# SSD stage of a hybrid decoder layer: exponentials, chunk evictions and the dt bank placed anew

## The edit

TensorE's list: the segment products of chunks 1 and 2 move from the end of tile T to behind the first two `chunk_in` of the next tile, that of chunk 0 to the end of the tile. ScalarE's list: the exponentials go with them, the four z SiLUs stand together, and the Ln and Exp of the norm follow behind them. VectorE's list: the evictions of `chunk_in` come ahead of the taps, and the product with the decays is a function of its own, `dve_mt`. The product for dt uses bank 5, which it shares with `b_y`, in place of bank 4.

```diff
--- before.py
+++ after.py
@@ -632,7 +632,7 @@
     b_cb = bank(3)[:, 320:434]
     b_yt = bank_bf(3)[:, 0:2 * TM].rearrange("p (b c) -> p b c", c=TM)
     b_sg, b_y, b_yo, b_gn = (bank(4), bank(7)), bank(5), bank(6), bank(7)
-    b_dt = bank(4)
+    b_dt = bank(5)
     Sg = lambda g: S[:, g * 512:(g + 1) * 512]
     hsl = lambda g: slice(8 * g, 8 * g + 8)
     cblk9 = lambda g, j: 16 + g if j == 0 else 20 + g if j == 1 else 4 * g + j - 2
@@ -772,7 +772,7 @@
 
     def pe_dt(tt):
         xm_ready(tt)
-        pe.wait_ge(a_e, 6 * tt)
+        pe.wait_ge(v_ytk, 3 * (tt - 1))
         for k in range(16):
             i_ = pe.h.matmul(out=b_dt[0:32, 0:TM], lhsT=Wdt[:, k, :], rhs=xm[:, k, XH + TM * tt:XH + TM * (tt + 1)], start=k == 0,
                              stop=k == 15)
@@ -835,6 +835,8 @@
         pe.wait_ge(v_mt, C + 1)
         pe.wait_ge(g_xdt, C + 1)
         pe.wait_ge(v_ytk, C)
+        pe.wait_ge(v_tk, min(T + 2, 3))
+        pe.wait_ge(a_dcb, min(T + 2, 3))
         for h in range(8):
             pe.h.matmul(out=b_y[0:114, h * 64:(h + 1) * 64], lhsT=MT[C % 2][0:114, h, :], rhs=Xdt[C % 2][0:114, h * 64:(h + 1) * 64],
                         start=True, stop=True)
@@ -877,9 +879,11 @@
             U(0)
             if chunks:
                 pe_chunk_in(T - 1, 0)
+                pe_seg(T - 1, 1)
             U(1)
             if chunks:
                 pe_chunk_in(T - 1, 1)
+                pe_seg(T - 1, 2)
             U(2)
             if T < 3:
                 pe_tk(T)
@@ -907,18 +911,14 @@
             U(7)
             if chunks:
                 pe_chunk_state(T - 1, 2)
-            if T < 12:
-                pe_seg(T, 0)
             U(8)
             if chunks:
                 pe_yt(T - 1, 0)
-            if T < 12:
-                pe_seg(T, 1)
             U(9)
             if chunks:
                 pe_yt(T - 1, 1)
             if T < 12:
-                pe_seg(T, 2)
+                pe_seg(T, 0)
 
     def act_tapm(T, j):
         g, n = T // 3, 6 * T + j
@@ -1011,18 +1011,24 @@
                 act_sbf(T - 1, 0)
             if P:
                 act_tapm(T, 0)
+            if chunks:
+                act_seg(T - 1, 1)
+            if P:
                 act_tapm(T, 1)
+            if chunks:
+                act_seg(T - 1, 2)
+            if P:
                 act_silum(T, 0)
                 act_tapm(T, 2)
                 act_silum(T, 1)
+            if T < 3:
+                act_decb(T)
             if T >= 2:
                 act_gsq(T - 2, 0)
                 act_gsq(T - 2, 1)
             if P:
                 act_tapm(T, 3)
                 act_silum(T, 2)
-            if T < 3:
-                act_decb(T)
             if chunks:
                 act_sbf(T - 1, 1)
             if T >= 2:
@@ -1039,16 +1045,14 @@
                 act_zsilu(T, 0)
                 act_silum(T, 5)
                 act_zsilu(T, 1)
+                act_zsilu(T, 2)
+                act_zsilu(T, 3)
+            if chunks and T % 3 and T < 12:
+                act_sbf(T, 0)
             if T >= 2:
                 act_rg(T - 2)
             if P:
                 act_seg(T, 0)
-                act_zsilu(T, 2)
-                act_seg(T, 1)
-                act_zsilu(T, 3)
-                act_seg(T, 2)
-            if chunks and T % 3 and T < 12:
-                act_sbf(T, 0)
 
     def dve_tapm(T, j):
         g, n = T // 3, 6 * T + j
@@ -1067,6 +1071,9 @@
         ve.wait_ge(p_ss, C - 1)
         ve.wait_ge(g_xw, C - 1)
         ve.h.tensor_copy(out=XB[C % 2][0:114, :], in_=b_tr[0:114, :]).then_inc(v_xb.sem, 1)
+
+    def dve_mt(T, c):
+        C = 3 * T + c
         ve.wait_ge(v_cbm, C + 1)
         ve.wait_ge(a_e, 2 * C + 2)
         ve.h.tensor_tensor(out=MT[C % 2][0:114, :, :], in0=Eb[C % 3][0:114, :, :],
@@ -1146,14 +1153,17 @@
             if T < 3:
                 dve_dtm(T)
                 dve_wm(T)
+            if chunks:
+                dve_chunk_in(T - 1, 0)
             if P:
                 dve_tapm(T, 0)
             if chunks:
-                dve_chunk_in(T - 1, 0)
+                dve_mt(T - 1, 0)
+                dve_chunk_in(T - 1, 1)
             if P:
                 dve_tapm(T, 1)
             if chunks:
-                dve_chunk_in(T - 1, 1)
+                dve_mt(T - 1, 1)
             if T < 2:
                 dve_xm(T + 1, range(0, 3))
             if P:
@@ -1169,6 +1179,7 @@
                 dve_tapm(T, 3)
             if chunks:
                 dve_chunk_in(T - 1, 2)
+                dve_mt(T - 1, 2)
             if T < 2:
                 dve_xm(T + 1, range(5, 7))
             if P:
```

## The program it belongs to

```python
xbc = silu(causal_dwconv(xbc, conv_w, conv_b))          # 4 taps
dt  = softplus(dt_raw + dt_bias)
a_cs = cumsum(dt * a)                                   # in each chunk
decay_in = exp(where(tril, seg(a_cs), -inf))            # seg: a_cs[l] - a_cs[s]
cb = einsum('bclgn,bcsgn->bgcls', Cc, Bc)
y_diag = einsum('bgecls,bcsgep->bclgep', cb[:, :, None] * decay_in, X)
states = einsum('bclgn,bgecl,bclgep->bcgepn', Bc, exp(a_cs[..., -1:] - a_cs), X)
# scan: h = h * exp(a_cs[..., -1]) + states;  y_off = (Cc . h) * exp(a_cs)
y = (y_diag + y_off + d_skip * xs) * silu(z)
y_ssm = rmsnorm(y by group) * ssm_norm_g
```

## Where the time went without the edit

| what | value |
|---|---|
| time, median of 3 | 3884.24 us (3875.59 to 3921.16) |
| the profiled execution | 3875.44 us, its span 3874.4 us |
| spans of the 8 cores | 3849.9 to 3874.4 us |
| mean granted TensorE clock | 0.939 to 0.949 |
| busy, of the span | PE 85%, DVE 51%, ACT 38%, POOL 25% |
| PE matmul, line 805 (units of this stage) | 1920 matmuls, 326.2 us busy |

### Profiler output for the unedited kernel

The page is one execution under the profiler, slowest core; times in us unless marked ns, Lnnn a source line. Parts: engine busy times, 40 slices in busy tenths (PEclk is TensorE's granted clock), DMA queues, the critical chain, the costliest instruction groups (busy, mean ns, idle before and its releaser), DMA issues.

```text
span 3874.4 us, 57702 instructions; the slowest of 8 cores (3849.9 to 3874.4 us)
## 1 busy us (share of the span) xinstructions
PE 3310.3 (85%) x19536; PEld 1840.4 (48%) x19536; DVE 1986.0 (51%) x2997; ACT 1472.1 (38%) x2333; POOL 978.3 (25%) x1016
## 2 busy tenths in 40 slices
PE   0598999999999885678887988898999999999976
PEld 0244444444444433345554554465655646555322
DVE  0465677666666654466676765113443434334124
ACT  1444555555555543355554455112211202112621
POOL 0003333333333321544453354102000000000013
PEclk9999999999999997789998998899999999999999
DMA  9312333322333413432021310454435434344233
GB/s 183 113 47 78 89 94 95 98 83 87 90 95 107 123 66 75 107 59 42 14 55 40 55 34 2 96 110 86 71 63 88 78 72 77 62 86 75 51 76 87
DMA packets 105207, 301.27 MB, mean 78 GB/s; under 512 B 12408, under 2 KB 56536, under 8 KB 101720
## 3 DMA queue, kind: packets, MB, share of 16 engines
q0 software_dynamic: 33952, 140.33, 20.4%
q1 hardware_dynamic: 70968, 157.24, 13.9%
HBM read 429.45 MB, written 8.39 MB: 113 GB/s over the span
## 4 chain that ended last, share of the span: by engine, by line
PE 66%; DVE 9%; issue 8%; ACT 7%; DMA 7%; POOL 2%; DVEq 1%; SPq 0%; ACTq 0%; POOLq 0%
PE psum L473 19%; PE psum L1684 16%; PE psum L1695 8%; PE psum L1601 6%; DMA arena<-xT 4%; PE psum L1861 3%; PE psum L805 3%; DMA arena<-x_rows 2%; PE psum L1337 2%; PE psum L488 2%; DVE arena L1059 2%; PE psum L412 1%; PE psum L499 1%; PE psum L1313 1%; DVE arena L543 1%
## 5 line engine op out<-in xcount | busy, mean ns | idle before, releaser
L473 PE MATMUL psum<-arena 128*128 128x483 bf16 x4800 | 1085.3, 380 | 4.9 <-DVE arena L318 4.9
L543 DVE SCALAR_TENSOR_TENSOR arena<-psum,arena 128x480 f32<-128x480 f32 x900 | 641.2, 712 | 392.1 <-ACT arena L513 361.9
L473 PEld LDWEIGHTS psum<-arena 128*128 128x128 bf16 x4800 | 474.0, 101 | 509.2 <-issue 64.8
L1684 PE MATMUL psum<-arena 128*128 128x344 bf16 x4224 | 626.8, 310 | 12.5 <-DVE arena L1757 12.5
L1684 PEld LDWEIGHTS psum<-arena 128*128 128x128 bf16 x4224 | 411.5, 97 | 227.6 <-issue 20.4
L513 ACT ACTIVATE arena<-psum,arena 128x480 f32<-128x480 f32 x300 | 224.6, 749 | 519.9 <-PE psum L473 519.9
L805 PE MATMUL psum<-arena 128*128 128x345 bf16 (+1 forms) x1920 | 326.2, 327 | 9.8 <-DVE arena L1059 8.1
L1695 PE MATMUL psum<-arena 128*128 128x512 bf16 x1408 | 317.7, 386 | 10.5 <-DVE arena L1766 5.7
L1714 ACT ACTIVATE arena<-psum,arena 128x1026 f32<-128x1026 f32 x88 | 106.2, 1207 | 567.0 <-PE psum L1684 567.0
L1735 DVE SCALAR_TENSOR_TENSOR arena<-psum,arena 128x1026 f32<-128x1026 f32 x88 | 113.2, 1286 | 337.0 <-ACT arena L1714 337.0
L805 PEld LDWEIGHTS psum<-arena 128*128 128x128 bf16 x1920 | 194.7, 103 | 119.1 <-issue 13.1
(11 more groups left out here) (216 smaller groups left out, 3933.0 us busy)
## 6 DMA issues: line engine op xcount, KB each, us to landing
arena<-x_rows SPq DMA_DIRECT2D x120, 484.0 KB
arena<-xT SPq DMA_DIRECT2D x240, 241.5 KB, 4.2
arena<-w_up POOLq DMA_DIRECT2D x88, 512.0 KB, 6.1
arena<-w_down POOLq DMA_DIRECT2D x32, 704.0 KB, 6.0
arena<-w_ssd POOLq DMA_DIRECT2D x40, 512.0 KB, 9.1
arena<-w_out POOLq DMA_DIRECT2D x16, 1024.0 KB, 8.8
arena<-w_qk POOLq DMA_DIRECT2D x20, 512.0 KB, 5.1
arena<-xT SPq DMA_DIRECT2D x48, 171.0 KB, 2.3
```

Of the source, the lines that this page charges most:

```text
L473: i_ = pe.h.matmul(out=ps_pj[c % 4][:, 0:NC], lhsT=Wp[:, i, k, :], rhs=xn[ti % 3][:, k, :], start=k == 0, stop=k == 15)
L543: ve.h.scalar_tensor_tensor(out=acc1[c % 4][:, :], in0=ps_pj[c % 4][:, k:k + TL], scalar=cw[:, cblk, k:k + 1], in1=acc1[c % 4][:, :], op0= ...
L1684: i_ = pe.h.matmul(out=bank(F % 2 * 3 + tt)[:, 0:344], lhsT=wup[F % 5][:, k, :], rhs=xn2[:, k, 342 * tt:342 * tt + 344], start=k == 0, sto ...
```

## A guess before measuring

TensorE was taken to bound the SSD stage, every wait of it moving the end. Per tile +8.0 +1.7 -5.2 -2.0 = +2.5 us, over ten tiles about +25 us; predicted 3906 us, between 3884 and 3930.

## On the chip

The edit cost 1.3% of the run time.

The changed kernel took 3926.4 us, the median of 4 runs (3924.18 to 3938.98). Against the kernel before, the ratio is 1.0126, 95% interval 1.0084 to 1.0169: slower by 1.3%, about 49 us on 3884. The profiled execution took 3924.18 us. All eight cores are long and even, 3904.2 to 3923.1 us, at a mean granted clock of 0.935 to 0.938. Many later runs of both kernels fell into a slower state of the chip, in which the cores of one die or of both have a lower clock; every ratio here leaves them out.

What follows compares the result with a forecast made beforehand.

Steps and rivals of the forecast that it cites:

- its own sum of +25 us: SSD stage: +8.0 +1.7 -5.2 -2.0 = +2.5 us per tile, over the ten tiles (2 to 11) with the norm.
- forecast 9.7: End of a tile: the later norm adds about 8.0 us of TensorE idling plus 1.7 us at the low clock.
- forecast 7.2: SSD stage, per tile: 5.2 us of TensorE waits removed, plus about 2 us from fewer units at the low clock.
- 5.2 us of waits: TensorE, per tile: 2.35 us before chunk 1's transposes, 2.05 us for the Ln, about 0.8 us of small waits, all gone.
- 2.0 us of clock: Units behind the removed waits take 2.48 us instead of 4.16, though not everywhere: on average about 2 us per tile.
- 8.0 us of waiting: TensorE idles before the second output transposes for Ln, Exp, scaling and sums: at least 7.0, about 8.0 us with SiLU and state copy.
- 1.7 us of clock: The unit behind TensorE's new long wait probably starts at the low clock: 1.7 us more per tile.
- the 3.52 read from before: VectorE's scaling for the norm, a link of the added chain, taken as 3.52 us from the profile before.
- In the first three tiles ... I take these as even.: First three tiles: dt no longer waits for the exponentials, but chunk products wait for dt's evictions; no net change.
- ScalarE drops four table loads per tile, off the path.: ScalarE in the SSD stage: four table loads fewer per tile, not on the path that sets the time.

Runs made afterwards that it cites:

- The second measurement: The changed kernel as it is, measured again against the kernel before, beside the run with the norm put back on the same chip: ratio 1.0099 (1.0070 to 1.0128).

## Afterwards

### Why the prediction named the cause and missed the size

**The main cause.** The changed kernel is slower because the norm's Ln and Exp moved behind the last z SiLU. From there a chain hangs on the end of every tile: 2.44 us from the table load to VectorE's start, 2.03 us of scaling, 1.05 us for the first sums, and only then TensorE's second output transposes. TensorE waited 70.0 us there, 6.3 to 6.9 us in each of ten tiles. With these two instructions alone put back and everything else of the change kept, the wait fell to 14.7 us and the ratio to the kernel before from 1.0099 to 0.9916: 71 us. So all the rest of the change is a gain of 0.8%, about 33 us (0.9894 to 0.9939, 24 to 41 us), and one misplaced pair loses it twice over.

**Forecast and outcome.** The prediction gave 3906 us, between 3884 and 3930 (its own sum of +25 us on 3884 would be 3909). The changed kernel took 3926.4 us, ratio 1.0126 against the forecast's 1.006. The direction and the chain were right; the measured loss of 49 us is more than twice the forecast 22. The second measurement gave 1.0099, 38 us. Of the 48.7 us between the profiled spans of the slowest cores (3874.4 and 3923.1 us), 38.5 lie between the stage's first unit and the next stage's first matmul (529.6 and 568.1 us); the other 10 us lie outside what was changed.

**The sum against eight steady tiles.** Tiles 3 to 10, from the first matmul of tile 3's first unit to that of tile 11's, all cores of one trace each:

| kernel | length, us | TensorE's waits in it, us | granted clock |
|---|---|---|---|
| before, three of the cores | 316.0 | 55.6 | 0.95 |
| before, five of the cores | 300.0 | 56.2 | 1.00 |
| changed | 341.5 to 345.0 | 78.5 to 80.6 | 0.90 |
| changed, norm put back | 282.4 to 282.6 | 38.2 to 38.4 | 0.98 |

The norm's place costs 59 us in eight tiles, 7.4 us per tile (forecast 9.7). The rest of the change gains 33.4 us on three cores and 17.4 us on five, 4.2 and 2.2 us per tile (forecast 7.2). Before, the two slowest cores were among the three with the lower clock, and the kernel's time is that of the slowest core.

**Removed: 5.2 us of waits and 2.0 us of clock per tile.** This is the step that failed, as the prediction put it: "so both go, with about 0.8 us of small waits around the other two segment products: 5.2 us per tile". The waits that it names did go, 39.6 us in these eight tiles or 5.0 per tile. But only 17 us net, 2.1 per tile, came off, as the waits in tiles 3 to 10 show, before (core 6) and with the norm put back (core 0):

```profile
PE psum L815 <- DVE arena L1069: 19.0, 8, 2.4
PE psum L828 <- ACT arena L968: 16.4, 8, 2.1
PE psum L849 <- DVE arena L1079: 15.4, 16, 1.3
PE psum L828 <- ACT arena L949: 4.2, 8, 0.5
```

```profile
PE psum L851 <- DVE arena L1087: 28.8, 16, 4.4
PE psum L862 <- DVE arena L1104: 9.4, 8, 1.2
```

- The state product's wait for VectorE's next eviction (L849, then L851) grew by 13.4 us. With the evictions alone moved up it grew as well, in the whole stage from 28.3 to 45.0 us, while the 28.5 us before the chunk transposes fell to 2.6, and the kernel gained only 0.34% (0.08 to 0.60), 13 us. The sum counted each wait taken away as won, without the next condition on the same engine.
- A new wait of 1.2 us per tile stands before the second output transposes, 9.4 us, even with the norm in its old place.
- The longest of the state product's waits, 4.4 us, stand behind VectorE's product with the decays where that ran long beside GpSimd (4.24 us in one such tile). This product reads two bf16 operands from the on-chip memory. Its 36 instructions took, before, after, and with the norm put back (busy us, mean ns):

```profile
L1072 DVE TENSOR_TENSOR arena<-arena 114x912 bf16<-114x912 bf16 x36 | 42.1, 1169 | 0.1
```

```profile
L1079 DVE TENSOR_TENSOR arena<-arena 114x912 bf16<-114x912 bf16 x36 | 52.6, 1461 | 0.1
```

```profile
L1080 DVE TENSOR_TENSOR arena<-arena 114x912 bf16<-114x912 bf16 x36 | 58.1, 1614 | 0.2
```

With the evictions alone moved they took 1226 ns, and the state product's wait grew almost as much (from 15.4 to 26.8 us in tiles 3 to 10). So the order of VectorE's list seems to bring most of that wait, and the longer products a smaller part; the split was not isolated.

The 2.0 us of clock per tile were right for the three cores with the lower clock (0.95 to 0.98; 16 us of the 33.4). On the five others the clock was 1.00 before and 0.98 with the norm put back: nothing was won there.

**Added: 8.0 us of waiting and 1.7 us of clock per tile.** The chain was named link by link, and each link was found; two sizes were off. The wait was 6.3 to 6.9 us, because the scaling took 2.03 us and not the 3.52 read from before. Before the change those four instructions ran beside a GpSimd product; in the long wait GpSimd is idle. A duration read where two engines run together does not carry over to where one runs alone. Counted against the run with the norm put back, the waits per tile grew by only 5.1 us, since 1.2 us stands at the same place there, and the state product waits less when TensorE comes later. The unit behind the wait took 4.18 us in place of 2.5, the forecast 1.7; all work of TensorE at the lower clock cost 2.3 us per tile.

**"In the first three tiles ... I take these as even."** In time they were, by luck of two shifts that were not sized. From the first unit to tile 3 the eight cores took 145.5 to 154.0 us before, 149.6 on average, and 151.7 to 154.7 after, 152.5 on average; of these 3 us the sum itself counts 2.5, for the norm in tile 2. Inside, tile 0 got shorter (47.9 to 56.9 us before, 44.4 to 46.7 after) and tile 1 longer (52.6 to 54.6 before, 59.3 to 60.4 after). The timeline after shows the new wait:

```profile
1646.17 0.57 DVE L1120 SCALAR_TENSOR_TENSOR arena<-arena 128x342 bf16<-128x342 f32 x1 [6.95 <-DMA arena<-xT]
...
1651.68 1.28 ACT L988 ACT_TABLE_LOAD   x1 [12.82 <-DVE arena L1145]
...
1653.37 0.95 PE L841 MATMUL psum<-arena 114*114 114x64 bf16 x8 [14.96 <-ACT arena L988]
```

The chunk product now waits for dt's copy on VectorE and an exponential behind it, and VectorE's list holds, ahead of that copy, the normalising of x, which itself waits for a DMA. With dt's bank alone moved, the ratio was 0.9998 (0.9969 to 1.0027), and a wait of 7.4 us before dt gave way to one of 8.2 us before chunk products.

**"ScalarE drops four table loads per tile, off the path."** Right: 61.6 us less work on ScalarE, no time won by it. With the norm put back, 20 of the 48 loads come back and the kernel is faster. The Trainium skill, page "ScalarE: Activation LUTs", section "Table sets: the hidden batching unit", advises batching activations by table set. The grouping followed that, and in the trace it bought idle time of ScalarE while it moved the one result that TensorE needed to the end of the queue.

**Left open.** The intervals of the two ratios of the change, 1.0126 and 1.0099, overlap; whether it costs 38 or 49 us is not settled. The 33 us of gain are measured as a sum; how much of it each part brings, and why the three cores had the lower clock before, was not isolated.

### What to carry to other kernels

Before instructions are grouped to save table loads, look for the one among them whose result another engine's list needs next, and keep that one where it was. When a wait is taken off the busiest engine, count it as gained only after the next wait of the same engine has been checked, since here over half of one came back one product later. Read the clock for the sum from several cores, and durations from a place where the same engines are at work beside it as in the new order.

### What the runs showed of the hardware

A VectorE product that takes 0.62 us at its shortest took up to 4.48 us beside GpSimd. One such case, timeline after:

```profile
2036.14 1.06 POOL L695 TENSOR_TENSOR arena<-arena 114x512 bf16<-114x512 bf16 x1
2037.11 4.25 DVE L1079 TENSOR_TENSOR arena<-arena 114x912 bf16<-114x912 bf16 x1
2037.15 1.05 POOL L699 TENSOR_TENSOR arena<-arena 114x512 bf16<-114x512 bf16 x1
2038.15 1.04 POOL L705 TENSOR_TENSOR arena<-arena 128x512 f32<-128x512 f32 x1
2039.15 1.70 POOL L687 TENSOR_TENSOR arena<-arena 114x912 bf16<-114x912 f32 x1
...
2041.61 0.58 PE L841 MATMUL psum<-arena 114*114 114x64 bf16 x8 [1.28 <-DVE arena L1079]
```

The product starts while GpSimd's L695 still runs. Three more GpSimd instructions follow that without a pause and end at 2040.85 us; the product ends at 2041.36, 0.51 us later, about its own length: it seems to have stood still until GpSimd paused. The Trainium skill, page "SBUF — State Buffer", section "SBUF: two separate sides", says that VectorE and GpSimd share a pair of ports as an exclusive lock, also where the VectorE instruction has two inputs from that memory and the GpSimd one reads it. By that page this is a block and not a slowdown, and the trace agrees; here it lasted through three further GpSimd instructions, and TensorE waited 1.28 us for the product.

With no wait of TensorE over 2.4 us in tiles 3 to 10, the granted clock of the kernel before was lower there on three of the eight cores (0.95) and not on the five others (1.00), with the same instructions and nearly the same waits (55.6 and 56.2 us); units at 4.16 us stood behind waits of 2.05 and 2.35 us. With waits of 6.3 to 6.9 us it was lower on all eight (0.89 to 0.91).
